# Queries stored by residues of the token number, and the branches in the order 16, 1, 4

## The edit

Q^T is stored with the tokens of each residue modulo 4 side by side. For dilation 16 the queries are then read at a step of 4 columns (before: 16), for dilation 4 at a step of 1 (before: 4), and for dilation 1 as four runs of 32, so the rows of a dilation-1 block come out ordered by residue. The bias table of dilation 1 is put in that order, and a block's output is stored by four DMAs of 32 rows (before: one of 128). The columns of K^T stay as they were. Dilation 1 is now the second branch and dilation 4 the third and last, so the earlier outputs are fetched, and the result stored, at a step of 4 rows.

```diff
-    QT = az.get(4 * 2048, BF16).rearrange("p (c t) -> p c t", c=4)
+    QT = az.get(4 * 2048, BF16).rearrange("p (c r a) -> p c r a", c=4, r=4)
...
+    def residue_rows(t, base, r):
+        return bass.AP(t, (base + r) * VROW, [[4 * VROW, 32], [1, VROW]])
...
-            ins = e.activation(out=QT[:, u[2], (u[1] - 4) * 512:(u[1] - 3) * 512], in_=src, func=AF.Copy, scale=0.125)
+            ins = e.activation(out=QT[:, u[2], :, (u[1] - 4) * 128:(u[1] - 3) * 128],
+                               in_=src.rearrange("p (a r) -> p r a", r=4), func=AF.Copy, scale=0.125)
...
+                if x < 8:
+                    dst = dst.rearrange("p (k r a) -> p k r a", k=2, r=4)
+                    src = src.rearrange("p (k a r) -> p k r a", k=2, r=4)
...
-    for bi, dil in ((2, 16), (1, 4), (0, 1)):
+    for bi, dil in ((2, 16), (0, 1), (1, 4)):
...
+    def ob_stored(n):
+        return 16 * min(n, 8) + 64 * max(n - 8, 0)
...
-            e.dma_start(out=ATT[m * 128:(m + 1) * 128, :], in_=att_st[m % 2]).then_inc(s_attw[m % 2], 16)
+            e.dma_start(out=v_rows(ATTt, blocks[32 + m][2] - 2048, 4, 512), in_=att_st[m % 2]).then_inc(s_attw[m % 2], 16)
...
+            elif b < 32:
+                e.wait_ge(s_od, b + 1)
+                for r in range(4):
+                    e.dma_start(out=residue_rows(OB[0], base - 2048, r), in_=ob_st[b % 2][32 * r:32 * r + 32, :]).then_inc(s_obw[b % 2], 16)
...
-                    e.dma_start(out=ob_in[m % 2][i], in_=OB[i].ap()[m * 128:(m + 1) * 128, :]).then_inc(s_obi[m % 2], 16)
+                    e.dma_start(out=ob_in[m % 2][i], in_=v_rows(OB[i], blocks[32 + m][2] - 2048, 4)).then_inc(s_obi[m % 2], 16)
...
+        def queries(rows, ch, t0, dil):
+            a = t0 // 4
+            if dil == 1:
+                return QT[rows, ch, :, a:a + 32]
+            return QT[rows, ch, t0 % 4, a:a + 127 * (dil // 4) + 1:dil // 4]
...
                         ins = e.matmul(pp[0][:, o0:o0 + 128], lhsT=KT[rows, ch, t0:t0 + 127 * dil + 1:dil],
-                                       rhs=QT[rows, ch, base - 2048:base - 2048 + 127 * dil + 1:dil],
+                                       rhs=queries(rows, ch, base - 2048, dil),
                                        start=True, stop=True, tile_position=(odd * 64, 0))
```

More of the change, by code:

```diff
@@ L155, in build @@
     GS = dscr("GS", [T + 128, 512], BF16).ap()
-    ATT = dscr("ATT", [T + 128, 512], BF16).ap()
+    ATTt = dscr("ATT", [T + 128, 512], BF16)
+    ATT = ATTt.ap()
     FSC = dscr("FSC", [8, 1152], F32)
@@ L160, in build, with v_rows @@
     SATT = dscr("SATT", [32, 64], F32).ap()
-    def v_rows(t, base, step):
-        return bass.AP(t, base * VROW, [[step * VROW, 128], [1, VROW]])
+    def v_rows(t, base, step, cols=VROW):
+        return bass.AP(t, base * cols, [[step * cols, 128], [1, cols]])
+    def residue_rows(t, base, r):
+        return bass.AP(t, (base + r) * VROW, [[4 * VROW, 32], [1, VROW]])
     def sb(name, cols, dt, parts=128):
@@ L689, in act_first @@
                 e.wait_ge(s_flip, x + 1)
-                e.activation(out=EB[:, x // 8, SLOT[x % 8], :], in_=ps[5][:, 0:256], func=AF.Copy).then_inc(s_eba, 1)
+                dst, src = EB[:, x // 8, SLOT[x % 8], :], ps[5][:, 0:256]
+                if x < 8:
+                    dst = dst.rearrange("p (k r a) -> p k r a", k=2, r=4)
+                    src = src.rearrange("p (k a r) -> p k r a", k=2, r=4)
+                e.activation(out=dst, in_=src, func=AF.Copy).then_inc(s_eba, 1)
         e.wait_ge(s_vm, 3)
@@ L853, in squares @@
             what, g = u
-            src = KT[:, :, g * 512:(g + 1) * 512] if what == "kT" else QT[:, :, (g - 4) * 512:(g - 3) * 512]
             for c in range(4):
@@ L859, in squares @@
                     e.wait_ge(s_nmm, m - 3)
-                e.tensor_tensor(out=sqb[c], in0=src[:, c, :], in1=src[:, c, :], op=ALU.mult).then_inc(s_sqd, 1)
+                dst = sqb[c]
+                if what == "kT":
+                    src = KT[:, c, g * 512:(g + 1) * 512]
+                else:
+                    src = QT[:, c, :, (g - 4) * 128:(g - 3) * 128]
+                    dst = dst.rearrange("p (r a) -> p r a", r=4)
+                e.tensor_tensor(out=dst, in0=src, in1=src, op=ALU.mult).then_inc(s_sqd, 1)
         for q in range(4):
@@ L1155, in att_out @@
             e.wait_ge(s_at1, m + 1)
-            e.dma_start(out=ATT[m * 128:(m + 1) * 128, :], in_=att_st[m % 2]).then_inc(s_attw[m % 2], 16)
+            e.dma_start(out=v_rows(ATTt, blocks[32 + m][2] - 2048, 4, 512), in_=att_st[m % 2]).then_inc(s_attw[m % 2], 16)
         def block_done(b):
             bi, dil, base, _, _ = blocks[b]
-            if bi:
+            if b < 16:
                 e.wait_ge(s_od, b + 1)
-                e.dma_start(out=v_rows(OB[bi - 1], base - 2048, dil), in_=ob_st[b % 2]).then_inc(s_obw[b % 2], 16)
+                e.dma_start(out=v_rows(OB[1], base - 2048, dil), in_=ob_st[b % 2]).then_inc(s_obw[b % 2], 16)
+            elif b < 32:
+                e.wait_ge(s_od, b + 1)
+                for r in range(4):
+                    e.dma_start(out=residue_rows(OB[0], base - 2048, r), in_=ob_st[b % 2][32 * r:32 * r + 32, :]).then_inc(s_obw[b % 2], 16)
             elif b > 32:
@@ L1168, in block_done @@
                     for i in range(2):
-                        e.wait_ge(s_obw[i], 16 * (10 + 2 * (m // 4)))
+                        e.wait_ge(s_obw[i], ob_stored(10 + 2 * (m // 4)))
                 if m >= 2:
@@ L1324, in out @@
             e.wait_ge(s_pv, 2 * b + 2)
-            if bi:
+            if b < 32:
                 if b >= 2:
-                    e.wait_ge(s_obw[b % 2], 16 * (b // 2))
+                    e.wait_ge(s_obw[b % 2], ob_stored(b // 2))
                 e.tensor_copy(out=dst, in_=o).then_inc(s_od, 1)
@@ L1332, in out @@
                 if m < 2:
-                    e.wait_ge(s_obw[b % 2], 16 * 16)
+                    e.wait_ge(s_obw[b % 2], ob_stored(16))
                 else:
@@ L1424, in build @@
     s_ot, s_at, s_xf = s_attw, s_olw, s_obw + s_obi
-    OT0, AT0, XF0 = 128, 128, 256
+    OT0, AT0, XF0 = 128, 128, (ob_stored(16), ob_stored(16), 256, 256)
     s_gt = [sem("gate_in%d" % i) for i in range(2)]
@@ L1750, in ln1 @@
         def ln1(q):
-            e.wait_ge(s_xf[q % 4], XF0 + 16 * (q // 4 + 1))
+            e.wait_ge(s_xf[q % 4], XF0[q % 4] + 16 * (q // 4 + 1))
             for half in range(2):
```

## What the kernel has to compute

```
DILATIONS = ((128, 1), (512, 4), (2048, 16))        # (window, dilation), 8 heads x 64
def dilated_branch_prompt(q, k, v, window, dil, rel_bias):
    # queries of one residue modulo dil, in blocks of 128, see their own
    # block of keys of that residue and the block before it
    qb = qs.reshape(N, nb, Q_BLOCK, H, Dh); kb, vb = band(ks), band(vs)
    logits = jnp.einsum('nbqhd,nbkhd->nbhqk', qb, kb) * HD_ATT ** -0.5 + bias
    p, lse = softmax_stats(where(valid, logits, -inf))
    return einsum('nbhqk,nbkhd->nbqhd', p, vb), lse
def mix_dilations(branches):                        # the three branches
    w = softmax(stack(lse)); return sum(w_i * o_i)
# beside it: retention with 4 heads x 128 in chunks of 128 tokens; then
# mix = concat(A, B) @ w_out, LN, feed-forward of 4096, LN
```

## Where the time went without the edit

| | |
|---|---|
| time, median of 3 runs | 1320.2 us (1316.27 to 1325.89) |
| profiled execution | 1323.99 us, span 1322.3 us on core 4, the slowest (1300.5 to 1322.3 us) |
| TensorE busy | 1079.7 us, 82% |
| VectorE, ScalarE, GpSimd busy | 563.8, 370.3 and 580.3 us |
| L1212 score matmuls | x768, 73.4 us busy |
| L565 projections | x1021, 237.9 us busy |
| L1289 exponentials, ScalarE | x96, mean 1115 ns |
| chain that ended last | PE 68%, DMA 10%, DVE 8% |

### One profiled run, no edit

One profiled execution on the slowest core, in us unless ns is written; L12 is line 12 of the kernel. 1 busy time (PEld: TensorE's weight loads), 2 busy tenths in 40 slices (PEclk: granted clock), 3 DMA queues, 4 the chain that ended last, 5 costly groups with the idle time before them and its releaser, 6 DMA issues.

```text
span 1322.3 us, 22436 instructions; the slowest of 8 cores (1300.5 to 1322.3 us)
## 1 busy us (share of the span) xinstructions
PE 1079.7 (82%) x6883; PEld 549.7 (42%) x6998; DVE 563.8 (43%) x1394; ACT 370.3 (28%) x567; POOL 580.3 (44%) x704
## 2 busy tenths in 40 slices
PE   2687889999349999997525279998999899999995
PEld 1344546443215555554412135444444444444442
DVE  0131324223636678788637410467017701760022
ACT  0121222322014555565512123111322133213200
POOL 5374756544003334447631146332672267225722
PEclk9797999999669999999557689999999999999998
DMA  9789865975245565554569988321782278106501
GB/s 150 126 123 159 139 107 90 198 172 134 75 117 129 139 153 135 140 166 147 174 192 196 187 156 141 65 73 72 129 158 71 78 136 163 49 32 119 89 32 48
DMA packets 97818, 163.87 MB, mean 124 GB/s; under 512 B 11068, under 2 KB 53308, under 8 KB 96680
## 3 DMA queue, kind: packets, MB, share of 16 engines
q0 software_dynamic: 31952, 74.24, 35.8%
q1 hardware_dynamic: 63440, 79.79, 20.9%
q10 hardware_dynamic: 2312, 8.41, 1.6%
HBM read 196.74 MB, written 39.88 MB: 179 GB/s over the span
## 4 chain that ended last, share of the span: by engine, by line
PE 68%; DMA 10%; DVE 8%; issue 5%; POOL 5%; ACT 2%; POOLq 1%; SPq 1%; DVEq 0%; ACTq 0%
PE pp L1600 17%; PE pp L1573 17%; PE pp L565 14%; PE pp L541 6%; PE pp L1212 4%; PE pp L1546 4%; DMA arenaZ<-GS 3%; DMA arenaX<-w_in 2%; DMA arenaY<-c_cs 1%; PE pp L1589 1%; ACT arenaX L1289 1%; POOL arenaX L837 1%; POOL gT L860 1%; DVE arenaX L1346 1%; PE pp L1230 1%
## 5 line engine op out<-in xcount | busy, mean ns | idle before, releaser
L565 PE MATMUL pp<-arenaX,arenaY 128*128 128x512 bf16 (+2 forms) x1021 | 237.9, 377 | 25.8 <-DMA arenaX<-w_in 9.7
L1573 PE MATMUL pp<-arenaY 128*128 128x512 bf16 x999 | 232.4, 388 | 15.3 <-ACT arenaY L1656 13.1
L1600 PE MATMUL pp<-arenaX,arenaY 128*128 128x512 bf16 x1002 | 221.8, 379 | 3.5 <-POOL arenaY L1824 2.2
L1824 POOL TENSOR_TENSOR arenaY<-arenaY 128x512 bf16<-128x512 f32 x128 | 132.7, 1037 | 100.4 <-ACT arenaY L1673 100.3
L565 PEld LDWEIGHTS pp<-arenaX,arenaY 128*128 128x128 bf16 x1080 | 99.9, 100 | 144.8 <-issue 55.0
L1573 PEld LDWEIGHTS pp<-arenaY 128*128 128x128 bf16 x1024 | 99.1, 99 | 132.7 <-issue 24.4
L1600 PEld LDWEIGHTS pp<-arenaX,arenaY 128*128 128x128 bf16 x1024 | 99.7, 98 | 121.1 <-issue 3.1
L1289 ACT ACTIVATE arenaX<-pp,negm 128x1024 bf16<-128x1024 f32 x96 | 107.0, 1115 | 148.9 <-PE pp L1212 142.7
L823 POOL TENSOR_TENSOR arenaY<-arenaY 128x256 bf16<-128x256 f32 (+4 forms) x76 | 47.3, 623 | 219.3 <-DVE arenaY L740 219.0
L1673 ACT ACTIVATE arenaY<-pp 128x512 f32<-128x512 f32 x128 | 76.4, 597 | 164.2 <-PE pp L1573 123.9
L1346 DVE TENSOR_TENSOR arenaX<-arenaX,arenaY 128x1024 bf16<-128x1024 bf16 x96 | 86.9, 905 | 71.3 <-ACT arenaX L1289 68.3
(11 more groups left out here) (195 smaller groups left out, 1499.3 us busy)
## 6 DMA issues: line engine op xcount, KB each, us to landing
arenaY<-w_up POOLq DMA_DIRECT2D x64, 512.0 KB, 6.0
arenaY<-xt POOLq DMA_DIRECT2D x49, 256.0 KB, 7.0
arenaX<-VV SPq DMA_DIRECT2D x69, 130.0 KB, 3.2
OB<-arenaX SPq DMA_DIRECT2D x32, 260.0 KB, 2.3
arenaY<-OB SPq DMA_DIRECT2D x32, 260.0 KB, 3.0
arenaX<-w_down POOLq DMA_DIRECT2D x8, 1024.0 KB, 13.5
arenaX<-w_in POOLq DMA_DIRECT2D x28, 256.0 KB, 16.0
arenaX<-xt POOLq DMA_DIRECT2D x26, 256.0 KB, 6.5
```

What stands on the lines that cost most here:

```text
L565: ins = e.matmul(out[:, c0:512], lhsT=x_t[:, c, :], rhs=wj[j][:, c, c0:512], start=c == 0, stop=c == 7)
L1573: ins = e.matmul(ps[use % 4], lhsT=wup[rk % 4][:, k % 2, c, :], rhs=x1T[:, c, :], start=c == 0, stop=c == 7)
L1600: ins = e.matmul(ps[use % 4], lhsT=hT[:, c, t * 128:(t + 1) * 128], rhs=wdn[:, c, half * 512:(half + 1) * 512], start=c == 0, stop=c == 31)
L1824: e.tensor_tensor(out=hT[:, k, :], in0=relu_t[hk % 2], in1=relu_t[hk % 2], op=ALU.mult).then_inc(s_hT, 1)
```

## Timing with the edit

Run time went down by 1.1%.

The changed kernel took 1307.8 us (median of 4 runs) against 1319.8 us of the kernel before: the ratio is 0.9893, with a 95% interval from 0.9859 to 0.9927, so 12 us less by the medians and 14 us less by the ratio (10 to 19 us), where 4.5 us less were forecast.

What follows compares the result with a forecast made beforehand. It took TensorE's score matmuls as only one bound of the second stage, other waits limiting the gain. Terms of -5, -1.5, +0.5 and +1.5 us summed to -4.5 us: 1315.5 us, range 1306 to 1323.

Steps and rivals of the forecast that it cites:

- the term of -5 us: Dilation 16, first 32 halves: queries at step 4 shorten the groups; at most 7 us less by the paces, 5 taken.
- the term of -1.5 us: Middle branch: dilation 1 replaces dilation 4 at its third-branch pace of 2.81 us; 32 x 0.05 = 1.6 us, 1.5 taken.
- cap of 1.6 us: Middle branch: the most that dilation 1 in place of dilation 4 was reckoned to gain, 32 x 0.05 us.
- the term of +0.5 us: Third branch, 16 groups beside the retention: dilation 4 costs up to 0.05 us more in each, 0.5 us.
- the term of +1.5 us: Last 16 groups, TensorE's clock at half: a strided key operand adds perhaps 0.1 us to each, 1.5 us.
- the way to a slower end: Keys set the group's time: dilation 16 gains nothing, the last 16 groups grow 0.48 us each, 7.7 us: 1328 us.

## Afterwards

### Why the prediction had the direction and not the size

The second stage, which holds the attention, runs 96 halves of 4 heads: 0 to 31 are dilation 16, 32 to 63 the middle branch (dilation 4 before, 1 after the change) and 64 to 95 the third; the projections and the retention of the own tokens end with half 79. A group is the 8 score matmuls of a half. The times of halves are means of the 8 cores in one profiled execution.

**The cause of the gain.** Reading the queries at a shorter step makes the score matmuls shorter, in halves in which TensorE sets the pace (in the middle branch of the changed kernel it was busy for 0.92 of the time). With that step alone shortened in the kernel before (16 to 4 columns in dilation 16, 4 to 1 in dilation 4), the second stage fell from 278.2 to 263.1 us; with the step of the keys alone shortened it took 278.4 us. The change itself brought it to 266.2 us, 12.0 us less, and the kernel from 1319.8 to 1307.8 us (ratio 0.9893).

**Which operand costs.** The prediction left it open and gave the queries a half or more. They carry nearly all: a group of 8 score matmuls in dilation 16 took 1.09 us before, 1.03 us with shorter key steps, 0.61 us with shorter query steps. The Trainium skill bears on this in "SBUF — State Buffer", in the note on cachelines in the section "Door 1: The DMA port swizzle": consecutive reads within one line of 16 bytes go at full bandwidth, and each step to another line costs. The trace agrees for a step of 16 columns, 32 bytes, the slowest at 1.09 us. It disagrees where the page calls steps of up to 8 bf16 free: with the keys at 4, a group took 0.57 us with queries at a step of 4 columns and 0.35 us at a step of 1. The measurement decides: a step of 8 bytes is not free for the moving operand.

**The first 32 halves, the term of -5 us.** They gained 9.9 us (104.8 to 94.9 us). The prediction rightly saw that not all of the shorter group would come through, and capped the gain at 32 x 0.22 = 7 us by the paces of dilation 16 and 4, 3.08 and 2.86 us a half. Those paces were mis-read. They were counted as whole groups in a window, 26 in 80 us and 21 in 60 us, and one group more or less in the second shifts its pace by 0.14 us, a large part of the difference sought. By the starts of the exponentials the paces of the second 16 halves of each were 50.3 / 16 = 3.14 us and 44.5 / 16 = 2.78 us, which would have put the cap at 32 x 0.36 = 11.5 us. The first 16 halves, left out of the count in part, gained as well (54.5 to 49.1 us). Of the 0.48 us that a group lost, 9.9 / 32 = 0.31 us came through.

**The middle branch, the term of -1.5 us.** It gained 6.2 us (89.1 to 82.9 us). This is the step of the prediction that failed most, against its own cap of 1.6 us: it took the pace of dilation 1 in the third branch, 2.81 us a half, as what dilation 1 would run at in the middle. Dilation 1 ran there at 82.9 / 32 = 2.59 us. In the third branch each block also adds the outputs of the two earlier branches, takes reciprocals and fetches from DRAM, and the middle has none of that; which of these slows it was not tested. The 2.81 us was itself a count of groups. By the starts the third branch ran at 48.5 / 16 = 3.03 us, slower than the 2.78 us of dilation 4 in the middle, so this way of reckoning, with exact paces, would have forecast a loss. That the term had the right sign is luck. The gain doesn't need the new order: with the query steps alone shortened and the order kept, dilation 4 in the middle took 83.1 us. Nor does it need the new storage: with the order alone changed, dilation 1 took 83.1 us there. Each of the two puts groups of 0.33 to 0.35 us where TensorE sets the pace, and the second gains nothing on top.

**Halves 64 to 79, the term of +0.5 us.** They lost 3.6 us (48.5 to 52.1 us), and the reason was another. The prediction charged the longer groups of dilation 4 and called the 48 further stores off the path. The groups were 0.35 us long, hardly more than the 0.33 us of dilation 1, and the stores were on the path: with one store of 128 rows for a block in place of four of 32, these halves took 48.8 us. The four issues of the last blocks of dilation 1 stand in SyncE's queue ahead of the fetch that the third branch waits for (2.45 us from the first issue to the fetch, against 0.48 us with one store). The whole loss lies in two halves right behind it: half 66 took 5.93 us for 3.20 of before (TensorE waits there for GpSimd, whose next work stands behind the addition of the fetched outputs), and half 67 took 3.39 us for 2.45, at a granted clock of 0.58 for 1.00. Whether the wait brought the lower clock was not tested.

**The last 16 halves, the term of +1.5 us, and the way to a slower end.** The prediction added 0.1 us a half for the strided keys. The halves took 36.2 us for 35.9, and a group 0.57 us at half clock for the 0.56 us that dilation 1 had there, so the strided keys cost next to nothing. The slower end that the prediction feared needed the keys to set the length of a group, and fails with that: a shorter key step took only 0.06 us from a group.

**The sum.** Forecast: -5 -1.5 +0.5 +1.5 = -4.5 us. Measured: -9.9 -6.2 +3.6 +0.3 = -12.2 us by the rounded pieces, 12.0 us by the stage. The mechanism of the gain, a shorter step of the queries cut short by other waits, was right; two terms were too small because the paces that bounded them were too coarse or from another part of the kernel, and one missed the issues in the queue. The time lies inside the stated 1306 to 1323 us; "faster by over 1%" had been given 0.18, and the interval of the ratio, 0.9859 to 0.9927, reaches across that line.

### What to carry to other kernels

For a matmul with strided operands, cut the step of the moving operand first: here, from 16 columns to 4, it was worth 0.48 us in a group of 8 and the stationary one 0.06 us. When a bound comes from a pace, take the pace from starts of one repeated instruction over the same count of iterations, and from a stretch that has the same other work; and splitting a transfer in four is not free when the next stage's fetch stands behind it in the same queue. Where several forms of an operation take turns, put the cheap form where its engine sets the pace: with the order alone changed, and the groups of 0.33 us in the middle in place of those of 0.57 us, the stage gained 4.4 us without any group getting shorter.

### What the runs showed of the hardware that was not expected

A group of 8 matmuls of 64x128 by 128 columns took 0.33 us with both operands at a step of 1 and 0.35 us with keys at a step of 4; 0.56 us with queries at 4 and keys at 1, 0.57 us with both at 4; 0.61 us with queries at 4 and keys at 16; 1.03 us with queries at 16 and keys at 4; and 1.09 us with both at 16, all at the full clock. At half clock the step of 4 costs less: 0.64 us in a group with queries and keys at 4, against 0.57 us with queries at 1 and keys at 4, 0.07 us where it was 0.22 us at the full clock. Four contiguous runs of 32 columns cost as little as one of 128: 0.33 us. The issue of one store on SyncE's queue took from 0.32 to 1.01 us when four followed each other. After a wait of TensorE of 1.7 to 4.2 us in half 66 the granted clock of half 67 was 0.50 to 0.83 on all 8 cores; with one store it was 1.00 on all of them.
